# First-block mixer: another panel order, pool, taps and layer-norm products inside the attention loop, output products by weight rows

**Profile.** How to read it: one execution, slowest core, us unless ns; L and a number is a source line. 1 busy time by engine, 2 the same in 40 slices (tenths; PEclk the granted TensorE clock), 3 DMA queues, 4 the chain that set the end, 5 groups by cost and what they waited for, 6 DMA issues and landing times.

```text
span 2657.6 us, 35560 instructions
## 1 busy us (share of the span) xinstructions
PE 2275.3 (86%) x13940; PEld 1591.0 (60%) x13940; DVE 1050.6 (40%) x1597; ACT 718.0 (27%) x967; POOL 195.3 (7%) x339
## 2 busy tenths in 40 slices
PE   8999679989999589999959888888489869878785
PEld 7888478889889388888753333333285633333332
DVE  5555645565554545572561001000378531000101
ACT  4334533343334433352211010000245311010000
POOL 1001000000001000000001111111000011111110
PEclk9999789999999699999979999999799979999998
DMA  9776228757765067742268999999730289999996
GB/s 337 254 235 175 64 80 279 243 176 246 256 212 147 30 199 253 262 141 95 88 238 324 409 408 406 408 409 409 274 106 34 80 346 397 411 411 410 416 415 258
DMA packets 243208, 686.92 MB, mean 258 GB/s; under 512 B 29530, under 2 KB 168810, under 8 KB 188944
## 3 DMA queue, kind: packets, MB, share of 16 engines
q1 hardware_dynamic: 213584, 642.82, 64.8%
q10 hardware_dynamic: 15856, 22.24, 2.5%
q0 software_dynamic: 13648, 20.16, 2.5%
HBM read 682.70 MB, written 21.07 MB: 265 GB/s over the span
## 4 chain that ended last, share of the span: by engine, by line
PE 55%; DMA 22%; issue 9%; DVE 8%; ACT 3%; DVEq 2%; ACTq 1%; POOLq 1%; POOL 0%; SPq 0%
DMA expert_ahead<-in_w 19%; PE ps L693 13%; PE ps L694 13%; PE ps L695 13%; PE ps L1045 6%; PE ps L707 2%; DMA expert_rows<-work,row_of_slot_col 2%; PE ps L734 2%; PE ps L1063 1%; DMA router_rows<-work 1%; DVE w_lo L1735 1%; PE ps L1196 1%; ACT w_hi L1253 1%; PE ps L1211 1%; PE ps L829 1%
## 5 line engine op out<-in xcount | busy, mean ns | idle before, releaser
L1735 DVE TENSOR_TENSOR w_lo<-raw,w_hi 128x2048 fp32r<-128x2048 f32 x180 | 411.3, 2290 | 400.3 <-ACT w_hi L1253 399.8
L1253 ACT CAST w_hi<-raw 128x2048 fp32r<-128x2048 f32 x180 | 342.5, 1906 | 437.3 <-PE ps L695 413.5
L693 PE MATMUL ps<-t_hi,w_hi 128*128 128x256 f32 (+1 forms) x1568 | 455.7, 291 | 4.7 <-DVE w_lo L1735 4.6
L694 PE MATMUL ps<-t_lo,w_hi 128*128 128x256 f32 (+1 forms) x1568 | 453.6, 289 | 0.0
L695 PE MATMUL ps<-t_hi,w_lo 128*128 128x256 f32 (+1 forms) x1568 | 451.2, 288 | 0.0
L2385 DVE COPY work<-ps 128x512 f32<-128x512 f32 x64 | 44.3, 692 | 824.5 <-PE ps L1063 824.5
L693 PE MATMUL ps<-w_hi,t_hi 128*128 128x256 f32 (+1 forms) x1088 | 351.5, 323 | 16.5 <-DVE t_lo L1735 12.2
L694 PE MATMUL ps<-w_lo,t_hi 128*128 128x256 f32 (+1 forms) x1088 | 351.8, 323 | 0.0
L695 PE MATMUL ps<-w_hi,t_lo 128*128 128x256 f32 (+1 forms) x1088 | 351.8, 323 | 0.0
L693 PEld LDWEIGHTS ps<-t_hi,w_hi 128*128 128x128 f32 x1568 | 296.3, 189 | 24.3 <-issue 13.2
L1045 PE MATMUL ps<-raw,work 128*64 128x512 f32 x512 | 245.7, 629 | 70.7 <-DMA raw<-in_w 60.5
(11 more groups left out here) (341 smaller groups left out, 2429.8 us busy)
## 6 DMA issues: line engine op xcount, KB each, us to landing
expert_ahead<-in_w SPq DMA_DIRECT2D x188, 1024.0 KB
raw<-in_w SPq DMA_DIRECT2D x128, 1024.0 KB
work<-in_w SPq DMA_DIRECT2D x60, 1024.0 KB, 27.8
work<-in_w_mod SPq DMA_DIRECT2D x32, 1536.0 KB, 6.4
raw<-in_ffn_w_gate SPq DMA_DIRECT2D x44, 1024.0 KB, 8.8
raw<-in_ffn_w_up SPq DMA_DIRECT2D x44, 1024.0 KB, 9.7
raw<-in_ffn_w_down SPq DMA_DIRECT2D x44, 1024.0 KB, 4.9
raw<-in_w_in SPq DMA_DIRECT2D x18, 1024.0 KB, 5.3
```

The costliest lines, as they stand in the source:

```text
L693: pe.matmul(dst, a[0], b[0], start=start, stop=False)
L694: pe.matmul(dst, a[0], b[1], start=False, stop=False)
L1253: act.copy(slot(j)[0], src).then_inc(w_hi_ready, 1)
L1735: return dve.tensor_tensor(dst, src, hi.bitcast(F32), ALU.subtract)
```

**Timings so far.**

| | before |
|---|---|
| time, median of 3 runs | 2663.23 us |
| lowest and highest run | 2658.55, 2669.03 us |
| span of the profiled execution | 2657.6 us |
| PE busy, share of the span | 2275.3 us, 86% |
| DVE busy | 1050.6 us, 40% |
| ACT busy | 718.0 us, 27% |
| mean granted TensorE clock | 0.934 |
| mixer of layer 0, from its first product to the last sum | about 225 to 373 us of the span |
| mixer of layer 1 | about 802 to 950 us of the span |

**Reference program.**

```python
h = rms_norm(x, mix_norm[l])
u = h @ w_in[l]                                   # 1024 -> 2304 = 512 conv | 256 pool | 512 q | 512 k | 512 v
y_conv = conformer_conv(u[..., :512], ...)        # a * sigmoid(gate), 31 taps, layer norm, silu
y_pool = multiscale_pool(u[..., 512:768], ...)    # window means minus the input, a grouped product, a scale
q, k, v = jnp.split(u[..., 768:], 3, axis=-1)
q = rms_norm(q per head half, q_norm[l]) * HEAD_DIM ** -0.5
k = rms_norm(k per head half, k_norm[l])
o = diff_attention(q, k, v, lam, slopes)          # 4 heads, two softmaxes each, 2 blocks of 128 queries
y_attn = rms_norm(o, attn_subln[l]) * (1 - lambda_init)
x = x + concat([y_conv, y_pool, y_attn]) @ w_out[l]
```

**Patch.** The panels of `w_in` are loaded and multiplied in the order q, q, k, k, conv, conv, v, v, pool. The first scores are issued after seven and a half panels. The remaining one and a half panels, the pool products, the taps, and the sums of the layer norm stand between the steps of the attention loop, and so do the splits of the pool panel and of the first three panels of `w_out`. The square roots and the silu of ScalarE stand behind the last exponential. Each of the first three `w_out` panels is multiplied by its weight rows in three parts: pool rows, attended rows, convolution rows; the fourth panel follows whole. The shifted copies of the gated signal and the tap weights have other places in memory, and the tap weights are loaded after the transposes of q and k. Lines marked "..." are left out; moved bodies that stay the same but for their bank are not shown.

```diff
+MIX_ORDER = (3, 4, 5, 6, 0, 1, 7, 8, 2)
...
-        zrep = w(R0, 2 * 4 * ZW).rearrange("p (c q n) -> p c q n", c=2, q=4)
-        tapw = [w(a, 1024).rearrange("p (q j m) -> p q j m", q=4, j=TAP_STEPS) for a in (R0 + 2304, R3 + 5120)]
+        zrep = once[:, :, 2048:2048 + 4 * ZW].rearrange("p c (q n) -> p c q n", q=4)
+        tapw = [w(a, 1024).rearrange("p (q j m) -> p q j m", q=4, j=TAP_STEPS) for a in (R2 + 2048, R3)]
...
-                panels(f"in{l}", A["w_in"][l], range(0, 9 * PC, PC))
+                panels(f"in{l}", A["w_in"][l], [PC * c for c in MIX_ORDER])
...
+                def rows_part(b, t, dst, wait_h=False):
+                    wt = hi3(slot(p + b))
+                    for kk in range(KD):
+                        if wait_h:
+                            hT_wait(n, kk)
+                        mm = product(dst, hT(kk, t), at(wt, slice(None), kk, slice(None)), kk == 0, kk == KD - 1)
+                    return mm
+                def rows_panel(b, bank, half, wait_h=False):
+                    pe.wait_ge(w_ready, p + b + 1)
+                    for t in range(2):
+                        mm = rows_part(b, t, ps[:, bank + t, half * 256:half * 256 + 256], wait_h and t == 0)
+                    mm.then_inc(panel_done, 1)
+                def chan_panel(b, bank):
...
+                def turned(i, src):
                     pe.wait_ge(qkn_ready, 2 * l + i + 1)
                     for t in range(2):
                         for h in range(4):
...
+                def weights_T(i):
                     pe.wait_ge(a_ready, 8 * l + i + 1)
                     for t in range(2):
+                        mm = pe.transpose(ps[:, 0, (i % 2) * 256 + t * P:(i % 2) * 256 + (t + 1) * P],
                                           a1[:, i % 2, t * P:(t + 1) * P], ident)
                     mm.then_inc(at_ready, 1)
+                def values(i):
+                    qt, h = divmod(i, 4)
                     pe.wait_ge(aT_ready, 8 * l + i + 1)
                     for t in range(2):
...
+                def taps(c):
+                    if c == 0:
+                        pe.wait_ge(taps_landed, 32 * (l + 1))
+                        pe.wait_ge(zrep_landed, 256 * (l + 1))
+                        pe.wait_ge(pooled_ready, l + 1)
...
+                def out_part(q, t, kks, first=False, last=False):
+                    wt = hi3(slot(po + q))
+                    for kk in kks:
+                        mm = product(ps[:, 2 * q + t, 0:256], T(2048 + kk * 256 + t * P, P),
+                                     at(wt, slice(None), kk, slice(None)), first and kk == kks[0], last and kk == kks[-1])
+                    return mm
...
+                if l == 0:
+                    pe.wait_ge(const_landed, 16 * CONST_DMAS)
+                rows_panel(0, 4, 0, True)
+                rows_panel(1, 4, 1)
+                rows_panel(2, 6, 0)
+                rows_panel(3, 6, 1)
+                chan_panel(4, 0)
+                chan_panel(5, 1)
+                turned(0, qn)
+                rows_panel(6, 2, 0)
+                turned(1, kn)
+                pe.wait_ge(w_ready, p + 8)
+                rows_part(7, 0, ps[:, 2, 256:512])
+                pe.wait_ge(qkT_ready, 2 * l + 2)
                 scores(0)
+                rows_part(7, 1, ps[:, 3, 256:512]).then_inc(panel_done, 1)
+                pe.wait_ge(w_ready, p + 9)
+                pe.wait_ge(act_mix_ready, 2 * l + 1)
+                rows_part(8, 0, ps[:, 1, 0:256])
+                pe.wait_ge(v_ready, l + 1)
+                scores(1)
+                pe.wait_ge(glu_ready, 2 * l + 1)
+                weights_T(0)
+                scores(2)
+                rows_part(8, 1, ps[:, 1, 256:512]).then_inc(panel_done, 1)
+                values(0)
+                weights_T(1)
+                scores(3)
+                pool_diff()
+                values(1)
+                weights_T(2)
+                scores(4)
+                pool_product()
+                values(2)
+                weights_T(3)
+                scores(5)
+                taps(0)
+                values(3)
+                weights_T(4)
+                scores(6)
+                taps(1)
+                values(4)
+                weights_T(5)
+                scores(7)
+                mean()
+                values(5)
+                weights_T(6)
+                values(6)
+                variance()
+                weights_T(7)
+                values(7)
+                pe.wait_ge(ys_lo, 2 * l + 1)
+                pe.wait_ge(lnvar_ready, l + 1)
+                for q in range(3):
+                    pe.wait_ge(w_ready, po + q + 1)
+                    out_part(q, 0, (2, 3), first=True)
+                attended_T(0)
+                for q in range(3):
+                    out_part(q, 1, (2, 3), first=True)
+                pe.wait_ge(ao_lo, 2 * l + 1)
+                for q in range(3):
+                    out_part(q, 0, (4, 5, 6, 7))
                 attended_T(1)
                 pe.wait_ge(ao_lo, 2 * l + 2)
+                for q in range(3):
+                    out_part(q, 1, (4, 5, 6, 7))
+                pe.wait_ge(ys_lo, 2 * l + 2)
+                for q in range(3):
+                    for t in range(2):
+                        mm = out_part(q, t, (0, 1), last=True)
+                    mm.then_inc(panel_done, 1)
+                pe.wait_ge(w_ready, po + 4)
+                for t in range(2):
+                    mm = out_part(3, t, tuple(range(KD)), first=True, last=True)
+                mm.then_inc(panel_done, 1)
...
+                split(p + 3)
+                head_squares(0)
+                split(p + 4)
+                head_root(0)
+                split(p + 5)
+                head_squares(1)
+                split(p + 6)
+                head_root(1)
+                split(p + 7)
+                act.wait_ge(panel_done, p + 6)
+                act.activation(sig, ps[:, 1, :].rearrange("p (c n) -> p c n", c=2), ACT.Tanh,
+                               scale=0.5).then_inc(act_mix_ready, 1)
+                split(p + 8)
+                turned_copy(0)
+                act.wait_ge(glu_ready, 2 * l + 2)
+                act.activation(lam[:, 2:4], lam[:, 0:2], ACT.Exp).then_inc(act_mix_ready, 1)
+                turned_copy(1)
+                split(p + 9)
+                exps(0)
+                act.wait_ge(panel_done, p + 8)
+                act.copy(v1[:, 0, :], ps[:, 2, :])
+                act.copy(v1[:, 1, :], ps[:, 3, :]).then_inc(v_ready, 1)
+                split(p + 10)
+                exps(1)
+                weights_T(0)
+                exps(2)
+                act.wait_ge(panel_done, p + 9)
+                act.copy(w(R2, 512), ps[:, 1, :]).then_inc(pool_copied, 1)
+                weights_T(1)
+                split(p + 11)
+                exps(3)
+                act.wait_ge(pool_ps_ready, 2 * l + 1)
+                act.copy(w(R2 + 512, 512), ps[:, 1, :]).then_inc(pool_copied, 1)
+                weights_T(2)
+                exps(4)
+                act.wait_ge(pool_ps_ready, 2 * l + 2)
+                for c in range(2):
+                    cp = act.activation(ystage[:, (2 + c) * 256:(3 + c) * 256], ps[:, 1, c * 256:(c + 1) * 256], ACT.Copy,
+                                        scale=cols1[:, l, 6 + c:7 + c])
+                cp.then_inc(pooled_ready, 1)
+                weights_T(3)
+                exps(5)
+                weights_T(4)
+                sub_squares(0)
+                exps(6)
+                act.wait_ge(convps_ready, l + 1)
+                for c in range(2):
+                    a = act.activation(conv_acc[:, c, :], ps[:, 1, c * SEQ:(c + 1) * SEQ], ACT.Identity,
+                                       bias=cols1[:, l, c:c + 1])
+                a.then_inc(conv_ready, 1)
+                weights_T(5)
+                act.copy(t_hi[:, 2560:3072], ystage[:, 512:1024]).then_inc(ys_hi, 1)
+                exps(7)
+                weights_T(6)
+                sub_root(0)
+                weights_T(7)
+                act.wait_ge(lnvar_ready, l + 1)
+                act.activation(sig[:, 0, :], dT[:, 0, :], ACT.Sqrt).then_inc(lnstd_ready, 1)
+                sub_squares(1)
+                attended_hi(0)
+                sub_root(1)
+                attended_hi(1)
+                act.wait_ge(ln_part_ready, 2 * l + 2)
+                for c in range(2):
+                    act.activation(ystage[:, c * 256:(c + 1) * 256], conv_acc[:, c, :], ACT.Silu,
+                                   scale=cols1[:, l, 2 + c:3 + c], bias=cols1[:, l, 4 + c:5 + c])
+                act.drain()
+                act.copy(t_hi[:, 2048:2560], ystage[:, 0:512]).then_inc(ys_hi, 1)
                 split(p + 12)
                 split(p + 13)
...
+                def variance_copy():
+                    dve.wait_ge(ln_sums_ready, 2 * l + 2)
+                    dve.tensor_scalar(dT[:, 0, :], ps[:, 1, 256:512], EPS, None, ALU.add).then_inc(lnvar_ready, 1)
...
```

(111 more changed lines are left out.)

182 lines of the change are left out of this document (51 added, 131 removed).

**Estimate beforehand.** TensorE's panels fill the front; a chain over VectorE, ScalarE and short products bounds the attention loop. Gains of some 20, 1 and 1 us a layer, some 22, were taken as 20; twice that from 2663 gives 2623 us, range 2606 to 2642.

**Effect.** New time over old: 0.9776, so faster.

The changed kernel takes 2603.68 us (median of 4 runs, 2598.46 to 2608.34) against 2662.65 us of the kernel before, measured beside it: a ratio of 0.9776, 95% interval 0.9762 to 0.9791.

The account below looks back on a forecast made before the run.

Parts of the forecast that it names:

- The entry of attention: Stretch ahead of the first biased scores: they start 47 to 48 us after 225.0 instead of 68.5, a gain of some 20.
- transposes and copies add about 4: Ahead of the first biased scores: transposes and copies add about 4 us to the 42.6 us of panels that remain.
- some 20: Predicted gain in us per layer from the first biased scores starting at 47 to 48 us instead of 68.5.
- the k norm now hides: Ahead of the first scores: the k norm runs under the conv panels; no size of its own was given.
- The loop: Attention loop, 293.5 to about 340: it hardly shortens, counted as 45 us, a gain of 1 us a layer.
- 17.5 us of moved work: Attention loop: TensorE takes 17.5 us of moved panels, pool and taps; with 22.9 busy before, 40 of 44 us.
- the convolution's layer-norm round trips: Attention loop: it loses the layer norm's round trips, a gain given no size of its own.
- The tail: From the last head's values to the last sum: 33 us become 32, a gain of 1 us a layer.
- the fourth panel's split shows: Tail: this split waits until the first output panel has ended, about 4 us, of which half shows.
- The discount: Last step of the sum: some 22 us gained per layer were taken as 20.
- The three terms: Gains per layer of the entry, some 20 us, the loop, 1, and the tail, 1: in all some 22.
- The way to no gain: Taps between steps, four VectorE splits and waiting scores stretch the loop 20 us a layer, late convolution stalls output: 2665 us.

**Why the prediction was right in direction and too small.**

The time fell by 59.0 us of 2662.65, to 2603.68 us; 40 were forecast, with a range whose lower end, 2606, lies 2.3 us too high. The main cause is that work TensorE used to do alone, ahead of the attention and behind it, now fills time in which TensorE sat idle: from the first to the eighth scores of layer 0 it was busy 51% of the time, and now is 86%. Putting one and a half weight panels back in front of the first scores cost 15.2 us, the taps as well another 4.9 us, and multiplying the output panels whole at the end cost 19.7 us by itself. Together these account for about 40 of the 59 (47 if the ratios are compared, 35 of 58 by the profiled mixers), provided that they add up, which no run shows. The rest was not undone piece by piece: by the profile the kernel with panels and taps in front still reached its first scores 7.6 us a layer earlier than the kernel before. The 2.9 us of pool products that moved into the loop and ScalarE's copies and function change, which now run beside panels, are the candidates, about 15 us over both layers; no run separates them.

**The entry of attention, forecast 20 us a layer earlier, was 23.2.** That taps, pool difference, one and a half panels and a wait would leave this path was right. The step that was mis-sized is "transposes and copies add about 4" to 42.6 us of panels. The transposes take 1.8 us, the copies run on ScalarE during the half panel, and TensorE never waits there: the scores start at 269.95 us, with TensorE busy throughout the 5 us ahead. The first biased scores came 45.6 us after 225.0, where 47 to 48 was forecast; the rest of the 3.2 us is that "some 20" was rounded down from 20.5 to 21.5, and that the 23.2 is counted from the norm. That the k norm now hides was right, but it was worth little alone: with its work moved forward in the kernel before, the first biased scores came 2.1 us earlier and the time stayed at 2660.29 us. Next to it stood 5.3 us of copies and one function change in ScalarE's list after the last panel, and the new order hides both. The Trainium skill, "ScalarE: Activation LUTs", section "What ACT_TABLE_LOAD costs", gives about 1283 ns for the table load and, with a drain, about 2.66 us for a whole switch. The trace agrees on the load, 1.28 us, and shows no such drain: the load follows the last copy, and the exponential for lambda the load, within 0.02 us each.

**The loop, forecast 1 us shorter, was 2.7.** The forecast that 17.5 us of moved work would fit was right in sum, and the 2.7 is a difference of two larger numbers. From the first to the eighth scores the loop became 4.7 us longer, 36.6 us against 31.8. From there to the end of the last head's values it became 7.4 us shorter, 7.4 against 14.8, because the norm of the attended rows, with its root, a function change and a transpose, no longer stands between two heads; this is read from the chains, as no run puts it back. The moved work was not free: with panels and taps in front the same stretch took 31.6 us, so the loop charged 5 us for the 15.6 us that the front paid in full, 2.1 in the three steps with half panels and 2.8 in the two with 64 tap matmuls each. That the taps cost only 2.5 us a layer when put back, against 7.6 for the panels, is in part the clock. With both in front the stage behind the eighth scores was 3.8 us shorter in layer 0 than with the panels alone, its output at 1.00 instead of 0.88; in layer 1 it was 0.5 us shorter, and there the taps cost 4.7 us. The loss of the convolution's layer-norm round trips, which the prediction counted as a gain, is not clear of noise: with that norm back among the steps the ratio was the same 0.9865, and the two mixers were 5.9 us longer in all.

**The tail, forecast 1 us shorter, was 2.9.** Its parts were named rightly: the pool rows and the first queries' rows fill the wait, and the fourth panel's split shows. TensorE waits 2.5 us for the last queries' low part and 1.5 us for that split, 4.0 in all; 2 had been allowed for the split. Before, it waited 4.61 us ahead of the last transposes and 1.45 ahead of the first product, 6.1 in all. A smaller part is the clock, which the sum left out: before, the output products began after a stretch at 0.50, some 24 matmuls stood 0.21 us apart, and the whole group ran at 0.89; now about half as many do, and the whole tail is at 0.93. The split by rows does more than the 2.9 us tell. With the panels multiplied whole after all norms the tail took 39.9 us, 6.4 more than in the kernel before, since the norms that left the loop now end in it; TensorE's idle time went to 12.0 us and its clock to 0.80. Splitting by rows takes back 9.3 us of that.

**The discount.** The three terms came to 22 us a layer and the prediction took 20, with no row behind it. The three gave 28.8 us in layer 0, and the medians differ by 59.0 over both. So the entry was forecast 3.2 us too small, the loop 1.7, the tail 1.9, and the discount took off 2 more: 8.8 us a layer, 17.6 of the 19.0 us that the forecast missed. No single step explains the miss; all four erred on the same side.

**The way to no gain** named in the prediction, a loop longer by 20 us a layer, did not happen. Its first part did: the taps between two steps delay the scores. They made two steps of 6.8 and 5.1 us that take 4.5 each with the taps in front, 2.8 us in all and not 20. Of the splits that it feared, VectorE has three in the loop, not four, as the pool panel's ends ahead of the first biased scores; one of the three is in the chain, for 2.20 us; even so the stretch with panels and taps in front, 31.6 us, was no longer than the 31.8 before.

**What to carry to other kernels.**

When one engine's work stands alone on both sides of a latency-bound loop, put it between the loop's steps in pieces: here 8.5 us of half panels made their steps 2.1 us longer and 7.0 us of taps, in pieces of 64 matmuls, made theirs 2.8 longer. When you take a latency out of the loop, such as a norm, look for it again behind the loop, and have other work ready to cover it there. Split an accumulated product by the rows that are ready first, so that it covers the wait for the rest, and read the granted clock of the idle stretch when you price the change, since filling it also speeds what follows. Price the loop with and without the moved work: here about two thirds of it was hidden and one third paid again. Compare stage by stage in both layers before you credit a stage, since a change of clock in a stage that the edit did not touch was worth up to 3.8 us here.

**What the runs showed of the hardware.**

The granted clock of TensorE was higher where its list was fuller, though not stretch by stretch. In layer 0's loop it was 0.61 before the change, 0.9 with panels and taps between the steps, and 0.64 again with both in front; but right behind the taps it was 1.00 with TensorE busy for 4.58 of 7.30 us. 1.00 stands for 2.4 GHz and 0.50 for 1.2 GHz. One group of 64 tap matmuls took 3.59 us and the equal group in the step before it 5.28 us. The same loop program, in the kernel with whole output panels, took 36.6 us in layer 0 at 0.92 and 0.89 and 33.8 us in layer 1 at 1.00. 128 filler matmuls whose results nobody reads raised the clock of their stretch from 0.65 to 0.89, and still made the kernel 6.3 us longer. The Trainium skill, "TensorE: Matmul & The Clock Gate", section "What's actually happening", gives the engine's clock these two states and lets them depend on how busy it has been recently; the durations agree, 0.21 us between matmuls after the idle stretch and 0.12 later.
